# Attention's PSUM banks in token order modulo 16, and one denominator product per head for every pattern

**Profiler page.** How to read it: one execution, slowest core, us unless ns; L and a number is a source line. 1 busy time by engine, 2 the same in 40 slices (tenths; PEclk the granted TensorE clock), 3 DMA queues, 4 the chain that set the end, 5 groups by cost and what they waited for, 6 DMA issues and landing times.

```text
span 520.7 us, 11745 instructions; the slowest of 8 cores (507.7 to 520.7 us)
## 1 busy us (share of the span) xinstructions
PE 423.8 (81%) x4244; PEld 225.9 (43%) x4244; DVE 370.7 (71%) x509; ACT 358.1 (69%) x558; POOL 59.8 (11%) x76
## 2 busy tenths in 40 slices
PE   0025889778688986999999976988899999997994
PEld 0025334333243332343344322765677777743441
DVE  1576757496678788988797653887867777568676
ACT  3111398969788977666846978975778878556553
POOL 1031000000000000000000000132242544400000
PEclk9999999979979997888888876676989999998998
DMA  7999961040010490203610009001900000456896
GB/s 211 331 313 221 213 152 68 5 158 1 18 65 1 108 170 7 81 3 80 151 52 1 1 7 294 26 3 18 149 3 3 4 3 4 123 152 194 280 305 242
DMA packets 15784, 54.95 MB, mean 106 GB/s; under 512 B 1648, under 2 KB 3824, under 8 KB 14064
## 3 DMA queue, kind: packets, MB, share of 16 engines
q1 hardware_dynamic: 12960, 45.81, 28.5%
q0 software_dynamic: 2768, 8.39, 10.2%
HBM read 52.10 MB, written 10.49 MB: 120 GB/s over the span
## 4 chain that ended last, share of the span: by engine, by line
PE 47%; ACT 18%; DVE 14%; issue 11%; DMA 6%; SPq 2%; POOL 1%; DVEq 0%; ACTq 0%; POOLq 0%
PE ps L695 9%; PE ps L652 9%; PE ps L531 8%; PE ps L623 6%; PE ps L512 6%; DMA big<-w_ada 6%; PE ps L526 4%; ACT big L889 3%; DVE big L1080 2%; ACT L779 2%; PE ps L557 2%; ACT big L715 1%; DVE big L1076 1%; DVE big L1110 1%; ACT big L729 1%
## 5 line engine op out<-in xcount | busy, mean ns | idle before, releaser
L531 PE MATMUL ps<-big 128*128 128x512 bf16 x384 | 96.2, 404 | 9.4 <-DVE big L1112 8.8
L889 ACT ACTIVATE big<-ps 128x1024 bf16<-128x1024 f32 x76 | 75.5, 1017 | 11.8 <-PE ps L623 11.1
L1174 DVE TENSOR_TENSOR big<-big 128x1024 bf16<-128x1024 bf16 x76 | 65.0, 881 | 23.2 <-ACT big L889 22.5
L652 PE MATMUL ps<-big 128*64 128x32 bf16 (+2 forms) x1784 | 75.9, 249 | 3.6 <-DVE big L1174 2.2
L512 PE MATMUL ps<-big 128*128 128x512 bf16 x256 | 66.6, 419 | 5.0 <-ACT big L729 4.3
L531 PEld LDWEIGHTS ps<-big 128*128 128x128 bf16 x384 | 38.2, 102 | 57.9 <-issue 29.4
L652 PEld LDWEIGHTS ps<-big 128*64 128x64 bf16 x1784 | 54.9, 127 | 16.0 <-issue 12.3
L695 PE MATMUL ps<-big 128*128 128x512 bf16 x256 | 57.5, 386 | 3.5 <-DVE big L1229 3.5
L623 PE MATMUL ps<-big 64*128 64x32 bf16 (+1 forms) x984 | 51.7, 252 | 6.8 <-ACT big L889 5.5
L512 PEld LDWEIGHTS ps<-big 128*128 128x128 bf16 x256 | 25.4, 105 | 52.6 <-issue 37.9
L623 PEld LDWEIGHTS ps<-big 64*128 64x128 bf16 x984 | 35.4, 137 | 24.5 <-issue 23.8
(11 more groups left out here) (118 smaller groups left out, 636.7 us busy)
## 6 DMA issues: line engine op xcount, KB each, us to landing
big<-x SPq DMA_DIRECT2D x32, 512.0 KB, 6.9
big<-w_ada SPq DMA_DIRECT2D x8, 1024.0 KB, 19.1
out<-big SPq DMA_DIRECT2D x15, 512.0 KB, 4.6
big<-w_att POOLq DMA_DIRECT2D x4, 1024.0 KB, 14.7
big<-w_ada SPq DMA_DIRECT2D x8, 512.0 KB, 4.7
big<-vscr SPq DMA_DIRECT2D x2, 2048.0 KB, 10.2
big<-w_lru POOLq DMA_DIRECT2D x8, 256.0 KB, 28.0
vscr<-big SPq DMA_DIRECT2D x1, 2048.0 KB, 13.7
```

Of the source, the lines that this page charges most:

```text
L531: ins = pe.matmul(o, lhsT=hT[:, kc, i * 128:(i + 1) * 128], rhs=W_[:, kc, :], start=(kc == 0), stop=(kc == 7))
L652: ins = pe.matmul(of, lhsT=lh, rhs=rh, start=fresh[what, a], stop=False, skip_group_check=True)
L889: act.activation(out=Pt[pt], in_=view(ps[:, sb_ * 512:sb_ * 512 + 1], [[512, 2], [1, 512]]), func=AF.Exp, scale=0.125).then_inc(sem("a_e"), 1)
L1174: dve.tensor_tensor(out=pv, in0=pv, in1=mview, op=ALU.mult).then_inc(sem("v_p"), 1)
```

**Old kernel.**

| what | value |
|---|---|
| time, three runs | 516.46, 517.13, 522.78 us (median 517.13) |
| span of the profiled execution, slowest core (core 7) | 520.7 us |
| spans of the eight cores | 507.7 to 520.7 us |
| mean granted TensorE clock of the core | 0.899 |
| TensorE busy | 423.8 us (81%), 4244 products |
| VectorE, ScalarE, GpSimd busy | 370.7, 358.1, 59.8 us |
| score products (L623) | 984, busy 51.7 us |
| value products (L652) | 1784, busy 75.9 us |
| exponentials (L889) | 76, busy 75.5 us |
| mask products (L1174) | 76, busy 65.0 us |

**Task.**

```python
def dilated_attention(q, k, v, window, dilation):
    L = S // dilation
    blk = window // dilation                  # 128 in all three patterns
    ...                                       # token t = dilation * n + r: one sequence per residue r
    qb = to_blocks(q)
    kc, vc = with_prev(to_blocks(k)), with_prev(to_blocks(v))
    scores = jnp.einsum('bhrnqd,bhrnkd->bhrnqk', qb, kc)
    valid = (dist >= 0) & (dist <= blk) & (blk_idx * blk + ki - blk >= 0)
    p = jnp.exp(jnp.where(valid, scores, NEG_INF) - m)
    denom = jnp.sum(p, axis=-1)
    out = jnp.einsum('bhrnqk,bhrnkd->bhrnqd', p, vc) / denom
    lse = m + jnp.log(denom)
...
wts = jax.nn.softmax(jnp.stack(lses, axis=0), axis=0)
att = jnp.einsum('pbhs,pbhsd->bhsd', wts, jnp.stack(outs, axis=0))
```

**Modification.** Numerator and denominator banks now hold the 512 queries of a chunk sorted by token modulo 16, that is, column 32 r + i is token 16 i + r. Queries are read in that order when scores are made, masks are kept in four permuted copies made once at the start, the values' products write into the new places, and the normalising product reads the banks in the new order and writes `TN` in token order. In kinds 2 to 4 the denominators, formerly one product per residue, are one product of 512 columns per head, as kinds 0 and 1 had.

```diff
-        o_mask = alloc(128)
+        o_mask = alloc(5 * 64)
...
+        KMASK = [maskT[:, 128 * (1 + k):128 * (2 + k)] for k in range(4)]
...
 def s_specs(c, j, a, kind):
...
-                    out.append((KT[rows, j, 128 * kb:128 * kb + 128], QT[rows, j, 128 * qb:128 * qb + 128], 128 * u, 128 * u + 128))
+                    out.append((KT[rows, j, 128 * kb:128 * kb + 128], view(QT[rows, j, 128 * qb:128 * qb + 1], [[1, 16], [16, 8]]),
+                                128 * u, 128 * u + 128))
...
-                    out.append((KT[rows, j, 512 * ck + r:512 * (ck + 1):4], QT[rows, j, 512 * c + r:512 * (c + 1):4],
+                    out.append((KT[rows, j, 512 * ck + r:512 * (ck + 1):4], view(QT[rows, j, 512 * c + r:512 * c + r + 1], [[4, 4], [16, 32]]),
                                 128 * r, 128 * r + 128))
...
 def pv_specs(c, j, a, kind, pt, bN, bD):
...
+            P_ = Pt[pt][:, a]
+            def dst(b, lo, dims):
+                return view(bank(b, lo, lo + 1, r0, r1), dims)
...
-                    mm.append((bank(bN, 128 * u, 128 * u + 128, r0, r1), V1[:, kb, h, :], Pt[pt][:, a, 128 * u:128 * u + 128], "N"))
-                lo = 128 * us[0]
-                mm.append((bank(bD, lo, 512, r0, r1), ones64, Pt[pt][:, a, lo:512], "D"))
+                    mm.append((dst(bN, 8 * u, [[32, 16], [1, 8]]), V1[:, kb, h, :], P_[:, 128 * u:128 * u + 128], "N"))
+                mm.append((dst(bD, 8 * us[0], [[8, len(us)], [32, 16], [1, 8]]), ones64, P_[:, 128 * us[0]:512], "D"))
...
-                    mm.append((bank(bN, r, 512, r0, r1)[:, ::4], V2[:, 4 * ck + r, h, :], Pt[pt][:, a, 128 * r:128 * r + 128], "N"))
-                    mm.append((bank(bD, r, 512, r0, r1)[:, ::4], ones64, Pt[pt][:, a, 128 * r:128 * r + 128], "D"))
+                    mm.append((dst(bN, 32 * r, [[128, 4], [1, 32]]), V2[:, 4 * ck + r, h, :], P_[:, 128 * r:128 * r + 128], "N"))
+                mm.append((dst(bD, 0, [[32, 4], [128, 4], [1, 32]]), ones64, P_, "D"))
...
-                    mm.append((bank(bN, r, 512, r0, r1)[:, ::16], V3[:, r, h, :], Pt[pt][:, a, 32 * r:32 * r + 32], "N"))
-                    mm.append((bank(bD, r, 512, r0, r1)[:, ::16], ones64, Pt[pt][:, a, 32 * r:32 * r + 32], "D"))
+                    mm.append((bank(bN, 32 * r, 32 * r + 32, r0, r1), V3[:, r, h, :], P_[:, 32 * r:32 * r + 32], "N"))
+                mm.append((bank(bD, 0, 512, r0, r1), ones64, P_, "D"))
...
-            dve.tensor_copy(out=maskT, in_=mask32).then_inc(sem("v_const"), 1)
+            dve.tensor_copy(out=TRI_LE, in_=mask32[:, 0:128]).then_inc(sem("v_const"), 1)
+            for kind in range(4):
...
+                dve.tensor_copy(out=dst, in_=src).then_inc(sem("v_const"), 1)
...
-                    mview = view((TRI_LE if kind in (0, 2) else TRI_GE)[:, 0:1], [[0, 2], [0, 4], [1, 128]])
+                    mview = view(KMASK[kind][:, 0:1], [[0, 2], [0, 4], [1, 128]])
...
-                dve.tensor_tensor(out=TN, in0=bank(4 + 2 * par), in1=LD[par], op=ALU.mult).then_inc(sem("v_tn"), 1)
+                sorted_ = lambda t: t.rearrange("p (r i) -> p r i", r=16)
+                dve.tensor_tensor(out=TN.rearrange("p (i r) -> p r i", r=16), in0=sorted_(bank(4 + 2 * par)), in1=sorted_(LD[par]),
+                                  op=ALU.mult).then_inc(sem("v_tn"), 1)
```

More of the change, by code:

```diff
@@ L116, in build_program @@
         gn_bc = f32v(o_gn, D)
-        maskT = b16v(o_mask, 256)
+        maskT = b16v(o_mask, 5 * 128)
         ones64 = b16v(o_ones64, 64)
@@ L217, in build_program @@
         TRI_LE = maskT[:, 0:128]
-        TRI_GE = maskT[:, 128:256]
+        KMASK = [maskT[:, 128 * (1 + k):128 * (2 + k)] for k in range(4)]
         o_xs5 = o_QT
@@ L966, in _ @@
             dve.wait_ge(sem("ld_mask"), 16)
-            dve.tensor_copy(out=maskT, in_=mask32).then_inc(sem("v_const"), 1)
+            dve.tensor_copy(out=TRI_LE, in_=mask32[:, 0:128]).then_inc(sem("v_const"), 1)
+            for kind in range(4):
+                tri = 128 * (kind % 2)
+                if kind < 2:
+                    src = view(mask32[:, tri:tri + 1], [[1, 16], [16, 8]])
+                    dst = KMASK[kind].rearrange("p (r i) -> p r i", r=16)
+                else:
+                    src = view(mask32[:, tri:tri + 1], [[1, 4], [4, 32]])
+                    dst = KMASK[kind].rearrange("p (r i) -> p r i", r=4)
+                dve.tensor_copy(out=dst, in_=src).then_inc(sem("v_const"), 1)
             dve.wait_ge(sem("a_sp"), 2)
```

**Forecast.** TensorE was taken to bound attention; 1.2 us saved a pair, or 0.7 if strided query reads cost, was taken as 0.85 us, over 16 pairs 13.6 us, giving 504 us, range 496 to 515.

**After the run.** The kernel now needs 4.7% more time.

The changed kernel took 540.62, 542.42, 550.0 and 553.28 us in its four runs (median 546.21), against 516.8 us before (median of 4, 515.57 to 522.78). The chip has slow executions, with a lower clock on some cores, and the last two are counted among them, so the ratios, and from here on the medians, are those of the fast ones: 541.5 us, ratio 1.0474, 95% interval 1.0425 to 1.0522. The kernel is slower by about 25 us.

What follows compares the result with a forecast made beforehand.

Steps and rivals of the forecast that it cites:

- TensorE bounds attention: Attention, 420 to 450 us: TensorE busy 29.5 of 30 us, about 7.5 us a pair, against 6.05 us of ScalarE.
- Value steps: 1.06 us to 0.63, 1.20 us to about 0.85: Value products of kinds 2 to 4: merged denominators save 0.43 us twice and 0.35 us in kind 4, together 1.2 us.
- Reading queries with a stride costs 0.24 us in kinds 0 and 1 only, if anything: Score steps: if the moving side causes the 0.40 to 0.64 us difference, 0.24 us is lost twice a pair.
- How it could end slower: PSUM runs and strided queries lose 0.14 us a pair, with broken 512-column writes about 0.4, near 523 us; over 2% slower 0.06.
- The granted clock: After the change, a denser TensorE may be granted less clock; no size was given.
- Early and late savings cancel: From 330 to 360 us, clock 0.71 lengthens TensorE's savings, but ScalarE and VectorE also finish the recurrence; taken to cancel.

**Why the prediction was wrong.**

The forecast was 504 us, 13 us faster; the kernel became about 25 us slower. The main cause is the order in which scores read the queries. With only that undone the kernel took 510.34 us against 517.61 before (ratio 0.9862); with only that done, 540.48 us (one timing). Queries 16 tokens apart are 32 bytes apart, and a score step of 1024 streamed columns then takes 1.09 us instead of 0.40 (adjacent) or 0.64 (every fourth). Below, a pair is two heads and 512 queries; of its five steps, kinds 0 and 1 are the window of 128, kinds 2 and 3 dilation 4, kind 4 dilation 16.

- **TensorE bounds attention.** Right. Its score and value steps set the pair's time both before (7.23 us at full clock) and after (8.37 us). The prediction had ScalarE, at 6.05 us a pair, stop the gain near 1.2 us; from its own 7.5 us that is 1.45, a slip that changed nothing.
- **Value steps: 1.06 us to 0.63, 1.20 us to about 0.85.** The sizes were right or nearly so (0.63 and 0.91 us), the reason given for the larger part was not. The prediction put it down to merging the denominators. With the denominators unmerged but written in runs of 32 columns, kinds 2 and 3 took 0.64 us: what had cost 0.43 us a step was writing every 4th PSUM column. Merging gained 0.28 us in kind 4. The 0.25 us put down for two products of 512 columns was an estimate; with two more of them issued in a step, the step took 0.22 us longer (0.85 instead of 0.63).
- **Reading queries with a stride costs 0.24 us in kinds 0 and 1 only, if anything.** This is the step that failed. The 0.24 us was the price of 8 bytes, read off the kernel before and applied to 32 bytes. A run that read queries at five distances measured 0.40 us a step at 2 bytes, 0.41 at 4, 0.62 at 8, 1.07 at 16 and 1.09 at 32. Kinds 0 and 1 lose 0.69 us each, and kinds 2 and 3, which go from 8 to 32 bytes and for which the prediction charged nothing, 0.45 us each: 2.28 us a pair where 0 to 0.48 was allowed. Against 1.15 us saved, a pair grows by 1.13 us; 1.14 was measured. The trace before had one step at 32 bytes, kind 4's, 1.25 us for the same 1024 columns; it was a warning but no measure, since its keys are 32 bytes apart too, and with the keys alone spread it took 1.17 us, with neither spread 0.57.
- **How it could end slower.** The prediction's way, broken PSUM writes slowing every kind, did not happen: kinds 0 and 1 write runs of 8 columns at the 0.63 us of contiguous ones. The strided queries that it counted with were there, at nearly five times the price.
- **The granted clock.** "A denser TensorE may be granted less clock afterwards" carried no price, and it looked to the wrong place. The clock fell inside attention: 0.50 on every core from 325 to 355 us, where it had been 0.61 to 1.00, and on cores 1 and 3 near 0.5 to 0.7 for most of 370 to 445 us, with fewer products issued than before (398 in 30 us on core 1, against 720 at a clock of 1.00). At half clock a pair takes 10.7 us instead of 8.37. At full clock the new reads cost about the same with the change and alone: a pair took 8.37 us against 6.17 with them undone, and 9.53 against 7.23 with them alone added. That undoing them was worth 31 us and adding them alone cost 23 is put down to this clock, without a run that isolates it. The kernel before, the one with the old reads and the one with the new reads and the old, slow value steps had 1.00 from 385 us on, on nearly all cores. With new reads and fast value steps it was about 0.50 for long stretches on some cores, whether the denominators were merged (541.5 us) or not (559.93 us), and with the last denominator product of each head issued twice still on one core in eight. So the merged products are not needed for half clock late in attention, and the strided reads alone did not bring it in the one execution that there is; it was seen only where they met the short value steps. What the chip counts when it lowers the clock was not isolated.
- **Early and late savings cancel.** They did not; the early stage gave less. Even without the strided reads the gain would have been about half of what was forecast, 7.3 us instead of 13. On core 0 nothing was gained before 387 us: ScalarE was busy 14.66 of 15 us from 315 to 330, VectorE 13.28 of 15 from 330 to 345, and the granted clock there was 0.61 where it had been 0.77. At each chunk's end the chain from normalising over GpSimd's two products and TensorE's sum back to ScalarE and VectorE, until now mostly covered by TensorE's work, is waited for (TensorE idle 1.14 and 1.61 us before two such sums, 0.48 and 0.56 before): the third chunk took 28.0 us instead of 30.65, where its four pairs alone would have saved four times 1.15 us.

The Trainium skill (Advanced Engine Details and Errata, SBUF Cachelines) has SBUF in lines of 16 bytes and wants at least two hits on a line for full speed. The plateau at one element a line agrees with it, 1.07 us at 16 bytes and 1.09 at 32; but at 8 bytes, two hits a line, the step took 0.62 us and not 0.40, and there the measurement decides. For PSUM the same page of the Trainium skill (PSUM Cachelines) says that any non-contiguous pattern slows matmuls. The trace agrees for every 4th column, 1.06 us against 0.64 in runs of 32. It does not for kinds 0 and 1, whose steps took 0.63 us both contiguous and in runs of 8, nor for kind 4's products of 32 columns, 1.20 us at every 16th column and 1.19 in runs.

**What to carry to other kernels.**

A layout change moves a stride from one operand to another; price each at its own distance in bytes, because the cost has steps and does not extrapolate. Here reading TensorE's moving operand was free to 4 bytes and took 2.7 times as long from 16 bytes on, and paying for the reordering in ScalarE's write instead (592 to 2442 ns a copy) still left the kernel 2.6% slower than before. Look for a step whose duration is the same at both levels of the granted clock, as the score step's 1.09 us was: the engine's own rate does not set it, though the profile calls the engine busy, and here the distance of its operand in bytes did.

**What the runs showed of the hardware.**

- Score steps with queries 32 bytes apart took 1.09 us at a granted clock of 1.00 and of 0.50 alike; value steps beside them went from 0.63 to 1.06 us.
- Weights 32 bytes apart cost 0.07 us in a step of 128-column products (0.47 against 0.40 us) and 0.60 us in one of 32-column products (1.17 against 0.57).
- PSUM runs of 8 columns cost value steps nothing (0.63 us). Writing every 4th column did, and unlike the strided reads it followed the clock: 16 products took 1.06 us at 1.00 and 1.92 at 0.50, in runs of 32 columns 0.64 and 1.06.
- TensorE stood at half clock for most of 325 to 445 us on core 1 while the profile shows it busy without a gap (30.00 of 30 us at 0.56), and two cores running one program can differ in it: 487 products in 30 us on core 0 at 1.00, 398 on core 1 at 0.56.
- ScalarE's copy of 512 bf16 columns out of PSUM took 2442 ns with its output 64 bytes apart, and 592 ns with runs of 128.
- VectorE's normalising product, 128x512 float32, went from 689 to 1072 ns when its output was written 64 bytes apart. In the changed kernel TensorE did not wait for the chain behind it; with the old reads it did.
